# RWKV scan of a hybrid encoder layer: masks applied in place, and another order of the work inside a chunk step

## The chip, the core and the metric

The kernel runs on one core of a Trainium2 chip. The metric is the device time of one execution in microseconds (us), lower is better. Three timed executions of the kernel before took 3808.92, 3808.95 and 3813.78 us (median 3808.95). A core has five engines that run side by side, each through its own queue in order: TensorE (PE, matrix products into PSUM), VectorE (DVE), ScalarE (ACT), GpSimd (POOL) and SyncE (SP, here only DMA issues). They wait for one another through semaphores.

## The reference

The program is one encoder layer for a prompt of 256 tokens and a sample of 1024 tokens: a SwiGLU block, a token mixing, cross-attention into 256 memory tokens, and a second SwiGLU block, each followed by a layer norm. The token mixing has two groups of heads, gated linear attention and RWKV-7, each in both directions of time. The change touches only the RWKV-7 recurrence:

```
def _rwkv7_scan(r, decay, k, v, kk, a, reverse):
    # S (B, H, N_v, N_k):  S_t = S_{t-1} (diag(w_t) - kk_t^T (a_t * kk_t)) + v_t^T k_t ;  y_t = S_t r_t
    def step(S, inp):
        r_t, w_t, k_t, v_t, kk_t, a_t = inp
        sa = jnp.einsum('bhij,bhj->bhi', S, -kk_t)
        S = (S * w_t[:, :, None, :] + sa[..., None] * (kk_t * a_t)[:, :, None, :]
             + v_t[..., None] * k_t[:, :, None, :])
        y = jnp.einsum('bhij,bhj->bhi', S, r_t)
        return S, y
    _, y = lax.scan(step, zeros, xs, reverse=reverse)

y = _rwkv7_scan(..., reverse=False) + _rwkv7_scan(..., reverse=True)      # 8 heads of 64, float32
```

## The kernel before

The scan (`rwkv_scan_phase`) cuts the 1280 tokens into N = 20 chunks of C = 64 tokens, 4 of the prompt and 16 of the sample, and walks them once. In step m direction 0 takes chunk m and direction 1 the mirrored chunk of the same sequence. Eight heads lie as 4 pairs (index q), the two heads of a pair (index s) on the lower and the upper 64 partitions. A chunk's tokens depend on one another through a triangular 64x64 system per head and direction, and the kernel builds the inverse of that system in levels that double the block size.

For chunk m the work is:

- ACT makes exponentials of the decays (`exponentials`, lines 1555 and 1556), POOL multiplies them into four operands per direction (`make`, lines 1378 to 1385), DVE transposes two of these (`turn`, line 1654), and ACT copies the transposes in 16 pieces of 32 partitions into their final order (`rows_out`, line 1565).
- PE turns v (`turn_v`, line 1403) for chunks that no earlier step has turned, which are the chunks of steps 0, 1 and 4 to 11; ACT copies the result (`v_out`, line 1571).
- PE forms two score matrices per direction: `score_b` (line 1415) into the PSUM bank RL of the direction, `score_k` (line 1426) into its bank KB. A bank holds, for every q, 64 columns of one product and 64 of another, side by side.
- DVE masks both products (`strict`, line 1631, and `masks_k`, line 1647), and takes from the first the entries of the lowest level, masks them (line 1638) and transposes them (line 1640): `lower`.
- Level 0 on PE (`raise_level`, lines 1436 and 1442): a product of the masked score with an identity (`stack_ident`) puts the masked score into the left half of bank RL, and the product with the transposed low entries is added to it. Levels 1 to 4: DVE masks and transposes the new entries out of RL, ACT copies the whole matrix out (`raised_out`, line 1579; for levels 1 to 4 it waits until DVE's mask has read it), PE adds the next product.
- The last level works on half blocks: `flip` (line 1450) turns a block by an identity product, DVE copies it (`flipped_out`, line 1659), `last_level` (line 1458) adds the final product, and ACT copies the inverse out (`inverse_out`, line 1586).
- `right_side` (lines 1471, 1473) forms the right side out of v and the state h; ACT copies it (`right_sides`, line 1593).

For the chunk n = m - 1, whose inverse is ready, the same step runs `solve` (line 1482), DVE's `solutions` (u, line 1667), `state` (lines 1493, 1495), DVE's `next_state` (h, lines 1671, 1683), and the answers in four quarters (`answer`, lines 1509 to 1513), which DVE adds to the output (`add_out`, line 1693).

The order is written out by hand, one queue per engine. PE's: solve(n), score_b(m), state(n), then four times a level of m for both directions followed by a quarter of the answers of n, then level 4, right side 0, both flips, right side 1, both last levels, turn_v(m+1), score_k(m+1). ACT's: 16 copies of rows_out, level 1's copies, the exponentials of chunk n+2 for both directions, the copies of levels 2 to 5, right sides, inverse, v. DVE's: solutions, strict, next_state, the levels, flipped_out, add_out, turn and masks_k of the next chunk. SP loads the chunks' inputs (`pack`) about two steps ahead.

Of the kernel before, what the change touches and what calls it, by code (L numbers as in the profile page):

```python
# [20 lines left out]
P = 128  # L21
# [1239 lines left out]
def rwkv_scan_phase(nc, pack_d, out, consts_d, sum_ones, mem, mem_d, bonus, bonus_d):  # L1261

    with ExitStack() as ctx:
# [35 lines left out]
        br_set, kr_set = each("br_set"), each("kr_set")  # L1299
# [15 lines left out]
        flip_bank = lambda i: bank(i)[:, 4 * C:6 * C].rearrange("p (q t) -> p q t", t=C // 2)  # L1315
        LOW = LEVELS - 1

# [75 lines left out]
        def _(pe):  # L1393
# [24 lines left out]
            def score_k(m):  # L1418
                for d in DIRS:
                    pe.wait_ge(made[d], 4 * m + 4)  # L1420
                    if m:
                        pe.wait_ge(kr_set[d], m)
                    flat = ar[d][m % 2].rearrange("p q a t -> p q (a t)")
                    for q in QS:
                        for s in HEADS:
                            mm = nc.tensor.matmul(bank(KB[d])[own(s), q * P:(q + 1) * P], k[d][own(s), q], flat[own(s), q], start=True, stop=True)
                    mm.then_inc(scored_k[d], 1)

            def raise_level(m, level):
                for d in DIRS:  # L1430
                    now_r = br[d][m % 2][:, :, 0]
                    if level == 0:
                        pe.wait_ge(br_set[d], m + 1)
                        pe.wait_ge(n_set[d], LOW * m + 1)
                        for s in HEADS:
                            nc.tensor.matmul(left(RL[d])[own(s)], stack_ident[own(s)], now_r[own(s)], start=True, stop=True)
                    else:
                        pe.wait_ge(r_set[d], LOW * m + level)
                    pe.wait_ge(nt_set[d], LOW * m + level + 1)
                    for q in QS:  # L1440
                        for s in HEADS:
                            mm = nc.tensor.matmul(left(RL[d])[own(s), q], n_t[d][own(s), q], now_r[own(s), q],  # L1442
                                                  start=False, stop=True, skip_group_check=True)
                    mm.then_inc(raised[d], 1)

            def flip(m, d):
                pe.wait_ge(r_set[d], LOW * (m + 1))
                for q in QS:
                    for s in HEADS:
                        mm = nc.tensor.matmul(flip_bank(RL[d])[quadrant(s, 1 - d), q], br[d][m % 2][quadrant(s, d), q, 0, part(1 - d)],  # L1450
                                              stack_ident[quadrant(s, d), part(d)], start=True, stop=True)
                mm.then_inc(flipped[d], 1)

            def last_level(m, d):
                pe.wait_ge(last_set[d], m + 1)
                for q in QS:
                    for s in HEADS:
                        mm = nc.tensor.matmul(left(RL[d])[quadrant(s, d), q, part(1 - d)], n_last[d][quadrant(s, 1 - d), q],
                                              br[d][m % 2][quadrant(s, 1 - d), q, 0, part(1 - d)],
                                              start=False, stop=True, skip_group_check=True)  # L1460
                mm.then_inc(x_done[d], 1)
# [57 lines left out]
            score_k(0)  # L1519
# [24 lines left out]

        @block.scalar
        def _(act):
            def exponentials(m):
                for d in DIRS:
                    act.wait_ge(loaded[m % 2][d], 64 * (m // 2 + 1))
                    if m:  # L1550
                        act.wait_ge(made[d], 4 * m)
                        if m >= 2:
                            act.wait_ge(edge_set, 2 * (m - 1))
                    g = pack[d][m % 2][:, :, G_COL + d * (C + 1):G_COL + (d + 1) * (C + 1)]
                    nc.scalar.activation(grown[d][m % 2][:], g, ACT.Exp, scale=DECAY_UNIT).then_inc(exps[d], 1)
                    nc.scalar.activation(decayed[d][:], g, ACT.Exp, scale=-DECAY_UNIT).then_inc(exps[d], 1)
# [16 lines left out]
            def raised_out(m, level):  # L1573
                for d in DIRS:
# [4 lines left out]
                    nc.scalar.copy(br[d][m % 2][:, :, 0], left(RL[d])).then_inc(r_set[d], 1)  # L1579

            def inverse_out(m):
                for d in DIRS:
# [3 lines left out]
                    nc.scalar.copy(x_t[d][:], left(RL[d])).then_inc(x_set[d], 1)  # L1586
# [8 lines left out]
            exponentials(0)  # L1595
            exponentials(1)
            v_out(0)
            for n in range(-1, N):
                m = n + 1
                if m < N:  # L1600
                    for d in DIRS:
                        for s in HEADS:
                            rows_out(m, d, s)
                    raised_out(m, 1)
                    if n >= 0 and n + 2 < N:
                        exponentials(n + 2)
# [3 lines left out]
                    raised_out(m, 5)  # L1610
                    right_sides(m)
                    inverse_out(m)
# [4 lines left out]
        def _(dve):  # L1617
# [7 lines left out]
            def strict(m):  # L1625
                for d in DIRS:
# [5 lines left out]
                    lower(m, 0, d)  # L1632

            def lower(m, level, d):
                if level:
                    dve.wait_ge(raised[d], LOW * m + level)
                now_r = left(RL[d]) if level else pairs(RL[d])[:, :, 0]
                nc.vector.tensor_tensor(n_sb[d][:], now_r, each_q(mask("level", d, level)), ALU.mult).then_inc(n_set[d], 1)
# [61 lines left out]
            for n in range(-1, N):  # L1700
# [5 lines left out]
                if n >= 0:  # L1706
                    next_state(n)
# [632 lines left out]
```

## Time and profile before

| | |
|---|---|
| time of the profiled execution | 3806.89 us |
| its span, first to last instruction | 3805.1 us |
| median of the three timed runs | 3808.95 us (3808.92 to 3813.78) |
| PE busy over the span | 3526.8 us (93%) |
| DVE, ACT, POOL busy | 1883.9 us (50%), 1013.5 (27%), 170.3 (4%) |
| mean granted TensorE clock | 0.967 of full speed |

Busy shares are over the whole program, most of which is dense products outside the scan. "Matmul" rows stand under PE, the loads of their stationary operand under PEld; a float32 product of 64x64 is listed as two of each. In a timeline row the first number is the start, the second the length from the first to the last instruction of the row, xN how many instructions it merges, and in square brackets how long the engine had been idle and what released it ("issue": it waited for nothing that the profile shows).

### The profile page before, as it was taken

The page shows a single profiled execution, that of the slowest core. Times are in us where ns is not written, and L with a number is a line of the kernel's source. Part 1 is how long each engine was busy: PE and PEld are TensorE (multiplying, and loading weights), DVE is VectorE, ACT ScalarE, POOL GpSimd, SP SyncE. Part 2 cuts the span into 40 slices and gives each one's busy share as a digit, 9 for nine tenths or more (in the row PEclk, how much of TensorE's full clock was granted, in tenths as well). Part 3 has the DMA queues.
Part 4 walks back from the last instruction along what each step waited for, and adds up shares of the span by engine and source line. Part 5 has one row for each costly group of instructions (what it writes and reads, how often), then busy time and mean ns, then how long its engine had stood idle before and what let it go on. Part 6 is the DMA issues. An engine that isn't in the chain of part 4 may idle for free. (4 is left out here: it accounts for less than half of the span.)

```text
span 3805.1 us, 65895 instructions
## 1 busy us (share of the span) xinstructions
PE 3526.8 (93%) x27384; PEld 3004.2 (79%) x27384; DVE 1883.9 (50%) x2785; ACT 1013.5 (27%) x1600; POOL 170.3 (4%) x326
## 2 busy tenths in 40 slices
PE   8999999999799993789999899799979999999997
PEld 7888888887677882779997688688858888888885
DVE  5444544444655304767776343313264445445446
ACT  2111111110433214456665621223141111111102
POOL 0000000000000000432221000000000000000000
PEclk9999999999899996889999999899989999999998
DMA  3100100010235422033333231001011001000101
GB/s 118 49 33 33 48 34 33 33 39 1 95 106 138 134 76 95 1 106 96 91 97 121 100 133 39 28 28 34 28 38 40 33 33 50 33 33 33 50 6 56
DMA packets 86120, 225.67 MB, mean 59 GB/s; under 512 B 6576, under 2 KB 55344, under 8 KB 79664
## 3 DMA queue, kind: packets, MB, share of 16 engines
q1 hardware_dynamic: 80944, 210.91, 16.8%
q10 hardware_dynamic: 4992, 12.06, 0.8%
q8 instruction: 145, 2.38, 0.3%
q14 instruction: 39, 0.32, 0.0%
HBM read 176.07 MB, written 46.87 MB: 59 GB/s over the span
## 5 line engine op out<-in xcount | busy, mean ns | idle before, releaser
L289 DVE TENSOR_TENSOR main_acc<-main_acc,ffn_psum 128x512 f32<-128x512 f32 (+1 forms) x1056 | 617.7, 598 | 853.4 <-PE ffn_psum L205 852.8
L194 PE MATMUL ffn_psum<-x_xh,ffn_wi_h 128*128 128x512 f32 (+1 forms) x2112 | 525.5, 357 | 30.2 <-DVE ffn_wi_l L278 18.2
L194 PE MATMUL ffn_psum<-x_xl,ffn_wi_h 128*128 128x512 f32 (+1 forms) x2112 | 525.2, 357 | 0.0
L194 PE MATMUL ffn_psum<-x_xh,ffn_wi_l 128*128 128x512 f32 (+1 forms) x2112 | 525.1, 357 | 0.0
L194 PEld LDWEIGHTS ffn_psum<-x_xh,ffn_wi_h 128*128 128x128 f32 x2112 | 372.8, 188 | 98.1 <-DVE ffn_wi_l L278 18.6
L194 PEld LDWEIGHTS ffn_psum<-x_xl,ffn_wi_h 128*128 128x128 f32 x2112 | 349.6, 188 | 61.2
L194 PEld LDWEIGHTS ffn_psum<-x_xh,ffn_wi_l 128*128 128x128 f32 x2112 | 349.9, 188 | 60.6
L205 PE MATMUL ffn_psum<-ffn_hid_h,ffn_wo_h 128*128 128x512 f32 (+1 forms) x1056 | 380.4, 360 | 12.5 <-DVE ffn_hid_l L297 10.0
L205 PE MATMUL ffn_psum<-ffn_hid_h,ffn_wo_l 128*128 128x512 f32 (+1 forms) x1056 | 377.7, 358 | 0.0
L205 PE MATMUL ffn_psum<-ffn_hid_l,ffn_wo_h 128*128 128x512 f32 (+1 forms) x1056 | 376.7, 357 | 0.0
L249 ACT CAST ffn_hid_h<-ffn_hid 128x1280 fp32r<-128x1280 f32 x44 | 55.6, 1265 | 1065.7 <-DVE ffn_hid L295 1065.7
L205 PEld LDWEIGHTS ffn_psum<-ffn_hid_h,ffn_wo_h 128*128 128x128 f32 x1056 | 198.8, 188 | 62.5 <-DVE main_acc L289 11.8
L205 PEld LDWEIGHTS ffn_psum<-ffn_hid_h,ffn_wo_l 128*128 128x128 f32 x1056 | 199.0, 188 | 31.5
L205 PEld LDWEIGHTS ffn_psum<-ffn_hid_l,ffn_wo_h 128*128 128x128 f32 x1056 | 199.2, 189 | 16.6
L1044 PE MATMUL mixin_psum<-x_xh,mixin_w_h 128*128 128x512 f32 (+1 forms) x648 | 186.2, 396 | 14.6 <-DVE mixin_w_l L1179 14.6
L245 ACT ACTIVATE ffn_hid<-ffn_psum 128x1280 f32<-128x1280 f32 x44 | 54.6, 1242 | 511.7 <-PE ffn_psum L194 511.7
L1044 PE MATMUL mixin_psum<-x_xl,mixin_w_h 128*128 128x512 f32 (+1 forms) x648 | 162.0, 358 | 0.0
L1044 PE MATMUL mixin_psum<-x_xh,mixin_w_l 128*128 128x512 f32 (+1 forms) x648 | 161.9, 358 | 0.0
L1044 PEld LDWEIGHTS mixin_psum<-x_xh,mixin_w_h 128*128 128x128 f32 x648 | 113.2, 189 | 55.2 <-issue 23.0
L1442 PE MATMUL rws_psum<-rws_br,rws_n_t 64*64 64x64 f32 x3200 | 131.7, 223 | 12.6 <-DVE rws_n_t L1640 3.6
L1442 PEld LDWEIGHTS rws_psum<-rws_br,rws_n_t 64*64 64x64 f32 x3200 | 118.3, 137 | 28.1 <-ACT rws_br L1579 21.6
L1565 ACT COPY rws_rows<-rws_bk_t 32x256 f32<-32x256 f32 x320 | 128.6, 402 | 7.4
(297 smaller groups left out, 5307.0 us busy)
## 6 DMA issues: line engine op xcount, KB each, us to landing
ffn_w_raw_in<-ffn_w_in_dram SPq DMA_DIRECT2D x44, 1024.0 KB, 5.2
rws_pack<-pack SPq DMA_DIRECT2D x160, 225.0 KB, 3.2
ffn_w_raw_out<-ffn_w_out_dram SPq DMA_DIRECT2D x44, 512.0 KB, 3.6
mixin_w_raw<-mix_w_in_dram SPq DMA_DIRECT2D x27, 512.0 KB, 3.6
pack<-mixin_pack SPq DMA_DIRECT2D x4, 2580.0 KB, 15.8
fin_raw<-ca_w_kv_dram SPq DMA_DIRECT2D x16, 512.0 KB, 3.6
pack<-mixin_pack SPq DMA_DIRECT2D x4, 1920.0 KB, 12.5
proj<-mixin_low ACTq DMA_DIRECT2D x12, 640.0 KB, 3.0
```

The source lines that it names most:

```text
L194: mm = nc.tensor.matmul(ps[:, at + c * BANK:at + c * BANK + tn], w[:, slot, cols], x[:, k, t0:t0 + tn], start=(k == 0 and j == 0), stop=(k ...
L205: mm = nc.tensor.matmul(ps[:, at:at + tn], w[:, slot, o * P:(o + 1) * P], h[:, t0:t0 + tn], start=(j == 0), stop=(j == 2))
L245: nc.scalar.activation(hid[:], ps[:, gate_at:gate_at + T], ACT.Silu).then_inc(silu_done, 1)
L249: nc.scalar.copy(hid_h[:], hid[:]).then_inc(hid_high, 1)
L289: nc.vector.tensor_tensor(acc[:, o, t0:t0 + tn], acc[:, o, t0:t0 + tn], ps[:, at:at + tn], ALU.add).then_inc(added, 1)
L1044: mm = nc.tensor.matmul(slot(n)[:, t0:t0 + tn], w[:, n % 2, k * P:(k + 1) * P], x[:, k, t0:t0 + tn], start=(k == 0 and j == 0), stop=(k == ...
L1442: mm = nc.tensor.matmul(left(RL[d])[own(s), q], n_t[d][own(s), q], now_r[own(s), q], start=False, stop=True, skip_group_check=True)
L1565: nc.scalar.copy(rows[d][m % 2][quadrant(s, j), :, :, part(i)], bk_t[d][quadrant(s, i), :, :, part(j)]).then_inc(rows_set[d], 1)
```

## The change

1. The identity products of level 0 are gone. `score_b` sets the start flag only on the first pair, so that later products add to what stands in the bank. After DVE has read bank RL for `strict` and for level 0's low entries, it multiplies the first product of every pair by the mask in place, in PSUM (`seeded`), and level 0's product is added to that. All levels now work on that place (`raw_r`), every second 64 columns of the bank, instead of its left half; `flip` uses the place beside it.
2. On PE, `raise_level` and `score_k` take one direction at a time. A quarter of the answers stands between the two directions of each of levels 0 to 3. `score_k(m+1, 0)` stands between the directions of level 4, `score_k(m+1, 1)` between the flips and the last levels. Both right sides follow the last levels, and `turn_v(m+1)` ends the step.
3. On ACT, the exponentials of chunk n+2 are split: direction 0 ahead of level 1's copies, direction 1 behind them. The inverse is copied ahead of the right sides.
4. On DVE, `next_state(n)` moves from ahead of level 1 to behind level 4, ahead of `flipped_out`.

```diff
@@ PE
-                            mm = nc.tensor.matmul(bank(RL[d])[own(s), q * P:(q + 1) * P], b[d][own(s), q], flat[own(s), q], start=True, stop=True)
+                            mm = nc.tensor.matmul(bank(RL[d])[own(s), q * P:(q + 1) * P], b[d][own(s), q], flat[own(s), q],
+                                                  start=(q == 0), stop=True, skip_group_check=True)
...
-            def raise_level(m, level):
-                for d in DIRS:
-                    now_r = br[d][m % 2][:, :, 0]
-                    if level == 0:
-                        pe.wait_ge(br_set[d], m + 1)
-                        pe.wait_ge(n_set[d], LOW * m + 1)
-                        for s in HEADS:
-                            nc.tensor.matmul(left(RL[d])[own(s)], stack_ident[own(s)], now_r[own(s)], start=True, stop=True)
...
+            def raise_level(m, level, d):
+                now_r = br[d][m % 2][:, :, 0]
+                if level == 0:
+                    pe.wait_ge(br_set[d], m + 1)
+                    pe.wait_ge(seeded[d], m + 1)
+                    pe.wait_ge(n_set[d], LOW * m + 1)
+                else:
+                    pe.wait_ge(r_set[d], LOW * m + level)
+                pe.wait_ge(nt_set[d], LOW * m + level + 1)
+                for q in QS:
+                    for s in HEADS:
+                        mm = nc.tensor.matmul(raw_r(RL[d])[own(s), q], n_t[d][own(s), q], now_r[own(s), q],
+                                              start=False, stop=True, skip_group_check=True)
+                mm.then_inc(raised[d], 1)
...
                 for level in range(4):
                     if more:
-                        raise_level(m, level)
+                        raise_level(m, level, 0)
                     if n >= 0:
                         answer(n, level // 2, level % 2)
+                    if more:
+                        raise_level(m, level, 1)
                 if more:
-                    raise_level(m, 4)
-                    right_side(m, 0)
+                    raise_level(m, 4, 0)
+                    if m + 1 < N:
+                        score_k(m + 1, 0)
+                    raise_level(m, 4, 1)
                     flip(m, 0)
                     flip(m, 1)
-                    right_side(m, 1)
+                    if m + 1 < N:
+                        score_k(m + 1, 1)
                     last_level(m, 0)
                     last_level(m, 1)
+                    right_side(m, 0)
+                    right_side(m, 1)
                     if m + 1 < N:
                         turn_v(m + 1)
-                        score_k(m + 1)
@@ ACT
+                    if n >= 0 and n + 2 < N:
+                        exponentials(n + 2, 0)
                     raised_out(m, 1)
                     if n >= 0 and n + 2 < N:
-                        exponentials(n + 2)
+                        exponentials(n + 2, 1)
...
+                    inverse_out(m)
                     right_sides(m)
-                    inverse_out(m)
@@ DVE
                     nc.vector.tensor_tensor(br[d][m % 2][:], pairs(RL[d]), each_q(both_of("kr_mask", d)), ALU.mult).then_inc(br_set[d], 1)
                     lower(m, 0, d)
+                    dve.wait_ge(n_set[d], LOW * m + 1)
+                    dve.wait_ge(br_set[d], m + 1)
+                    nc.vector.tensor_tensor(raw_r(RL[d]), raw_r(RL[d]), each_q(both_of("kr_mask", d)[:, 0]), ALU.mult).then_inc(seeded[d], 1)
...
                 if more:
                     strict(m)
-                if n >= 0:
-                    next_state(n)
                 if more:
                     for d in DIRS:
                         lower(m, 1, d)
...
                         lower(m, 4, d)
+                if n >= 0:
+                    next_state(n)
+                if more:
                     flipped_out(m)
```

## Rows read from the trace of the kernel before

**Rows 1.** Windows: stretch, length, busy time per engine (instructions), granted clock, DMA share, GB/s.
```profile
1677.88:2062.86 384.98, 370.37 (x10714) 349.66 (x10712) 282.33 (x643) 242.00 (x655) 101.01 (x180) 1.00 0.34 97
1716.83:1737.21 20.38, 19.91 (x591) 18.86 (x588) 14.98 (x35) 12.93 (x36) 5.62 (x10) 1.00 0.29 78
1924.34:1943.79 19.45, 18.98 (x560) 17.93 (x557) 14.99 (x36) 12.59 (x34) 5.61 (x10) 1.00 0.30 88
```

**Rows 2.** Waits over the scan: who waited for whom, us in total, times, longest.
```profile
PEld rws_psum L1458 <- issue: 2.6, 5, 0.8
```

**Rows 3.** Timeline of ACT over one step that turns v.
```profile
1860.44 0.65 ACT L1571 COPY rws_v_rows<-rws_psum 128x256 f32<-128x256 f32 x2 [0.59 <-PE rws_psum L1403]
1860.97 6.80 ACT L1565 COPY rws_rows<-rws_bk_t 32x256 f32<-32x256 f32 x16
1869.31 0.37 ACT L1579 COPY rws_br<-rws_psum 128x256 f32<-128x256 f32 x1 [1.53 <-DVE rws_n_sb L1638]
...
1870.49 0.42 ACT L1555 ACTIVATE rws_grown<-rws_pack 128x260 f32<-128x260 f32 x1
...
1871.13 0.41 ACT L1555 ACTIVATE rws_grown<-rws_pack 128x260 f32<-128x260 f32 x1
...
1878.15 0.37 ACT L1593 COPY rws_rhs<-rws_psum 128x256 f32<-128x256 f32 x1 [0.56 <-PE rws_psum L1473]
...
1882.25 0.65 ACT L1571 COPY rws_v_rows<-rws_psum 128x256 f32<-128x256 f32 x2 [0.59 <-PE rws_psum L1403]
```

**Rows 4.** Timeline of DVE in the same step.
```profile
1864.55 0.69 DVE L1631 TENSOR_TENSOR rws_br<-rws_psum,rws_consts 128x512 f32<-128x512 f32 x1 [0.46 <-PE rws_psum L1415]
...
1865.98 0.65 DVE L1631 TENSOR_TENSOR rws_br<-rws_psum,rws_consts 128x512 f32<-128x512 f32 x1
...
1867.37 0.65 DVE L1671 TENSOR_TENSOR rws_h_sum<-rws_h,rws_psum 128x512 f32<-128x512 f32 x1
...
1868.86 0.42 DVE L1638 TENSOR_TENSOR rws_n_sb<-rws_psum,rws_consts 128x256 f32<-128x256 f32 x1
...
1869.68 0.39 DVE L1638 TENSOR_TENSOR rws_n_sb<-rws_psum,rws_consts 128x256 f32<-128x256 f32 x1
...
1870.62 0.42 DVE L1638 TENSOR_TENSOR rws_n_sb<-rws_psum,rws_consts 128x256 f32<-128x256 f32 x1
```

**Rows 5.** Timeline of PE's weight loads in the same step.
```profile
1862.23 0.13 PEld L1482 LDWEIGHTS rws_psum<-rws_rhs,rws_x_t 64*64 64x64 f32 x1
...
1866.86 0.19 PEld L1436 LDWEIGHTS rws_psum<-rws_br,rws_consts 64*64 64x64 f32 x2
...
1867.76 0.19 PEld L1436 LDWEIGHTS rws_psum<-rws_br,rws_consts 64*64 64x64 f32 x2
...
1869.87 0.57 PEld L1442 LDWEIGHTS rws_psum<-rws_br,rws_n_t 64*64 64x64 f32 x16 [0.26 <-ACT rws_br L1579]
1870.66 0.57 PEld L1442 LDWEIGHTS rws_psum<-rws_br,rws_n_t 64*64 64x64 f32 x16 [0.22 <-ACT rws_br L1579]
1871.12 0.23 PEld L1509 LDWEIGHTS rws_psum<-rws_ar,rws_h 64*64 64x64 f32 x4
...
1876.93 0.23 PEld L1471 LDWEIGHTS rws_psum<-rws_v_rows,rws_kr 64*64 64x64 f32 x4
...
1878.04 0.49 PEld L1450 LDWEIGHTS rws_psum<-rws_consts,rws_br 32*32 32x32 f32 x32
...
1881.05 1.01 PEld L1403 LDWEIGHTS rws_psum<-rws_consts,rws_pack 64*64 64x64 f32 x32
1881.98 1.73 PEld L1426 LDWEIGHTS rws_psum<-rws_ar,rws_bk 64*64 64x64 f32 x32
```

**Rows 6.** Timeline of POOL in the same step: the last operand of direction 0.
```profile
1875.31 0.69 POOL L1385 TENSOR_TENSOR rws_ar<-rws_pack,rws_decayed 128x256 f32<-128x256 f32 x1
```

**Rows 7.** Timeline of PE's weight loads in the scan's first step.
```profile
1662.90 1.78 PEld L1442 LDWEIGHTS rws_psum<-rws_br,rws_n_t 64*64 64x64 f32 x32 [2.94 <-ACT rws_br L1579]
```

**Rows 8.** Window over the stretch behind that wait, columns as in rows 1.
```profile
1662.10:1668.90 6.80, 5.52 (x94) 5.20 (x96) 3.79 (x9) 2.49 (x7) 0.00 (x0) 0.50 0.27 85
```

More of the change, by code:

```diff
@@ L1314, in rwkv_scan_phase @@
         part = lambda i: slice(i * (C // 2), (i + 1) * (C // 2))
-        flip_bank = lambda i: bank(i)[:, 4 * C:6 * C].rearrange("p (q t) -> p q t", t=C // 2)
+        flip_bank = lambda i: pairs(i)[:, :, 1, part(0)]
         LOW = LEVELS - 1
+        raw_r = lambda i: pairs(i)[:, :, 0]
         def chunk_of(m):
@@ L1429, in raise_level, with score_k @@
-            def raise_level(m, level):
-                for d in DIRS:
-                    now_r = br[d][m % 2][:, :, 0]
-                    if level == 0:
-                        pe.wait_ge(br_set[d], m + 1)
-                        pe.wait_ge(n_set[d], LOW * m + 1)
-                        for s in HEADS:
-                            nc.tensor.matmul(left(RL[d])[own(s)], stack_ident[own(s)], now_r[own(s)], start=True, stop=True)
[L1437 to L1444, printed above, removed]
+            def score_k(m, d):
+                pe.wait_ge(made[d], 4 * m + 4)
+                if m:
+                    pe.wait_ge(kr_set[d], m)
+                flat = ar[d][m % 2].rearrange("p q a t -> p q (a t)")
+                for q in QS:
+                    for s in HEADS:
+                        mm = nc.tensor.matmul(bank(KB[d])[own(s), q * P:(q + 1) * P], k[d][own(s), q], flat[own(s), q], start=True, stop=True)
+                mm.then_inc(scored_k[d], 1)
@@ L1457, in last_level @@
                     for s in HEADS:
-                        mm = nc.tensor.matmul(left(RL[d])[quadrant(s, d), q, part(1 - d)], n_last[d][quadrant(s, 1 - d), q],
+                        mm = nc.tensor.matmul(raw_r(RL[d])[quadrant(s, d), q, part(1 - d)], n_last[d][quadrant(s, 1 - d), q],
                                               br[d][m % 2][quadrant(s, 1 - d), q, 0, part(1 - d)],
@@ L1518, in _ @@
             turn_v(0)
-            score_k(0)
+            score_k(0, 0)
+            score_k(0, 1)
             for n in range(-1, N):
@@ L1529, in _, with exponentials @@
                     if more:
[L1530 removed]
+                        raise_level(m, level, 0)
                     if n >= 0:
                         answer(n, level // 2, level % 2)
+                    if more:
+                        raise_level(m, level, 1)
                 if more:
[L1534 to L1535 removed]
+                    raise_level(m, 4, 0)
+                    if m + 1 < N:
+                        score_k(m + 1, 0)
+                    raise_level(m, 4, 1)
                     flip(m, 0)
                     flip(m, 1)
[L1538 removed]
+                    if m + 1 < N:
+                        score_k(m + 1, 1)
                     last_level(m, 0)
                     last_level(m, 1)
+                    right_side(m, 0)
+                    right_side(m, 1)
                     if m + 1 < N:
                         turn_v(m + 1)
[L1543 removed]
         @block.scalar
         def _(act):
[L1547 to L1556, printed above, removed]
+            def exponentials(m, d):
+                act.wait_ge(loaded[m % 2][d], 64 * (m // 2 + 1))
+                if m:
+                    act.wait_ge(made[d], 4 * m)
+                    if m >= 2:
+                        act.wait_ge(edge_set, 2 * (m - 1))
+                g = pack[d][m % 2][:, :, G_COL + d * (C + 1):G_COL + (d + 1) * (C + 1)]
+                nc.scalar.activation(grown[d][m % 2][:], g, ACT.Exp, scale=DECAY_UNIT).then_inc(exps[d], 1)
+                nc.scalar.activation(decayed[d][:], g, ACT.Exp, scale=-DECAY_UNIT).then_inc(exps[d], 1)
             def rows_out(m, d, s):
@@ L1578, in raised_out @@
                         act.wait_ge(n_set[d], LOW * m + level + 1)
-                    nc.scalar.copy(br[d][m % 2][:, :, 0], left(RL[d])).then_inc(r_set[d], 1)
+                    nc.scalar.copy(br[d][m % 2][:, :, 0], raw_r(RL[d])).then_inc(r_set[d], 1)
             def inverse_out(m):
@@ L1585, in inverse_out @@
                         act.wait_ge(u_done[d], m)
-                    nc.scalar.copy(x_t[d][:], left(RL[d])).then_inc(x_set[d], 1)
+                    nc.scalar.copy(x_t[d][:], raw_r(RL[d])).then_inc(x_set[d], 1)
             def right_sides(m):
@@ L1593, in right_sides @@
                     nc.scalar.copy(rhs[d][:], left(ST[d])).then_inc(rhs_set[d], 1)
-            exponentials(0)
-            exponentials(1)
+            for m in range(2):
+                for d in DIRS:
+                    exponentials(m, d)
             v_out(0)
@@ L1636, in lower @@
                     dve.wait_ge(raised[d], LOW * m + level)
-                now_r = left(RL[d]) if level else pairs(RL[d])[:, :, 0]
-                nc.vector.tensor_tensor(n_sb[d][:], now_r, each_q(mask("level", d, level)), ALU.mult).then_inc(n_set[d], 1)
+                nc.vector.tensor_tensor(n_sb[d][:], raw_r(RL[d]), each_q(mask("level", d, level)), ALU.mult).then_inc(n_set[d], 1)
                 dve.wait_ge(n_set[d], LOW * m + level + 1)
```

13 lines of the change are left out of this document (4 added, 9 removed).

## The prediction

> **What bounds the kernel now.** I began with the busy times by slice. The change touches only the RWKV scan, so I looked at that stretch by windows [rows 1]: 19 chunk steps, from one step's u to the next, take 384.98 us, 20.26 each, and PE is busy for 370.37 of them, DVE for 282.33, ACT for 242.00, at the full granted clock (1.00). PE looks like the bound, but busy time doesn't tell whose queue is waited for, so I read one step's timeline engine by engine (ACT [rows 3], DVE [rows 4], PE's weight loads [rows 5]). The reader is to see three things there.
>
> First, PE goes from one piece to the next with pauses of a few tenths, and some pauses are no wait at all but "issue": [rows 2] is one of three such rows, 11 pauses and 5.9 us together. A step without one takes 20.38 us where v is turned for the next chunk (8 of the steps from n = 1 to 18) and 19.45 where it is not (10 of them) [rows 1]. 8 x 20.38 + 11 x 19.45 is 377.0, so the pauses and the like make 8.0 of the 384.98 us.
>
> Second, DVE holds up level 1: `next_state` runs from 1867.37 to the mask of level 1 at 1868.86 [rows 4], though level 0's product for direction 0 was loaded by 1867.76 [rows 5].
>
> Third, ACT. Its queue is served in order. It copies the turned v at 1860.44, then makes 16 copies of `rows_out` without a pause (6.80 us from 1860.97), and only behind them stands the copy of level 1, at 1869.31, for which ACT had waited 1.53 us [rows 3]. These 1.53 us are all the room that the 6.80 us of copies have.
>
> **What one level costs.** From the start of ACT's level copy to PE's loads 0.56 us (1869.31 to 1869.87); from loads to DVE's mask 0.75 (to 1870.62); from mask to ACT's copy 0.45 (1868.86 to 1869.31) [rows 3 to 5]. One direction therefore needs 1.76 us a level. On PE, 16 loads of a level take 0.46 (1870.66 to 1871.12), so a quarter of the answers (24 loads) takes 0.70 and a right side (32 loads) 0.93. Mask and transpose hold DVE for 0.82 (1868.86 to 1869.68). A score takes 0.86 a direction (1.73 for two), flips 0.25 a direction, the last level the same (its matmuls are as many and as large), `turn_v` 0.93 (1881.05 to 1881.98) [rows 4, 5].
>
> **The edits, part by part.** (a) The identity products go. A direction of level 0 took 0.90 us with them (1866.86 to 1867.76) and should take 0.46 [rows 5]: 0.88 us of PE a step. (b) In their place DVE masks the score in place, 128x256, twice a step. No row has DVE writing PSUM. Nearest is the mask into SBUF of that size, 0.42 us [rows 4]; the mask of twice the size, 0.69, is the upper end, 0.3 the lower (a 0.37 us copy on ACT of that size [rows 3], a little less). I take 0.41, 0.82 a step. (c) `next_state`, 1.49 us, leaves the head of level 1 and goes behind level 4, where DVE waits for the flips anyway; who needs its h, the right sides, now comes later still. (d) Fillers between the directions: direction 1's raise waits 0.70 longer. (e) `score_k` moves from the end of the step into level 4 and the flips. Its operands come from POOL: direction 0's last one ended at 1876.00, 4.87 us after the second exponentials began (1871.13) [rows 3, 6]; direction 1's two follow after 1.4 us. DVE's masks of it then end ahead of the next solve instead of beside it. (f) The right sides go behind the last level, so `turn_v` is the last thing PE does ahead of the solve. (g) ACT makes the exponentials of direction 0 ahead of level 1's copy instead of behind it: 0.64 us (1870.49 to 1871.13) [rows 3]. Pack loads, the SP queue and POOL need nothing sooner than they have it: the exponentials move by 2.6 us at most, and only the first two chunks' ever waited for a load.
>
> **The new step.** Time runs from A, the start of ACT's copy for level 1, direction 0. PE: raise d0 at 0.56, answers 1.02, raise d1 1.72. Level 2: mask d0 at 1.31, so its raise at 1.31 + 0.45 + 0.56 = 2.32; d1's mask 2.47, raise 3.49, behind answers. Level 3: DVE is free at 3.29, raise d0 4.31; d1's mask 4.24, raise 5.47. Level 4: mask d0 5.06, raise 6.08; `score_k` d0 6.54 to 7.40; mask d1 6.22, raise 7.40. d1's result is copied at 8.15, its flip loads at 8.71; `score_k` d1 8.96 to 9.82; last levels to 10.31; right sides to 12.18; `turn_v` to 13.11. (POOL's operands: the second exponentials begin at 0.66, so 5.5 for direction 0 and 7.0 for direction 1, both in time.)
>
> Now ACT: v's copy starts 1.20 us after `turn_v` (1881.05 to 1882.25), at 13.38; `rows_out` 0.53 later (1860.44 to 1860.97), 13.91 to 20.71; exponentials to 21.35; there the next A begins [rows 3, 5]. Where no v is turned, ACT goes on from the second right side's copy (1.22 after that side's start, 1876.93 to 1878.15): 11.25 + 1.22 + 0.37 = 12.84, and A comes at 20.28.
>
> When is that copy due? The solve starts at 13.11; the first mask of `strict` 2.32 later (1862.23 to 1864.55) [rows 4, 5]. Each direction holds DVE for 1.43 (1864.55 to 1865.98) + 0.41 for the new mask, so level 1's mask comes 2.32 + 2 x 1.84 = 6.00 after the solve and the copy is due at 13.11 + 6.45 = 19.56. ACT is 1.79 us late. (Without v: the solve of d1 waits some 0.36 for its right side; due at 18.99, late by 1.29.) The change takes away the cover of ACT's 6.80 us: `score_k` stood beside them and now stands before them, and 0.64 us more is put in front. So (a) and (c) free PE and DVE for nothing, and (b) costs nothing even at 0.69: all of it lies in front of the wait for ACT. The step is 21.35 against 20.38, +0.97, and 20.28 against 19.45, +0.83. That is 8 x 0.97 + 10 x 0.83 = 16.1 us; the first step and the last, which have no such neighbour, are counted at nothing. The issue pauses, 8.0 us, are hidden where they fall between 13.11 and 21.35, where PE is ahead of ACT (0.39 of the step): 0.39 x 8.0 = -3.1. Sum: +13.0.
>
> **The clock.** PE will stand still from the end of raise 0 d1 (19.11 + 0.15 + 0.46 = 19.72) to 21.91: 2.2 us, without v 1.7. The nearest row is the scan's first step, where ACT is late in the same place: PE waits 2.94 us, its next 32 loads take 1.78 us instead of 2 x 0.46, and the granted clock is 0.50 (1.2 GHz) for the 6.80 us after [rows 7, 8]; pauses under 0.8 us left it at 1.00 [rows 1, 2]. At 0.50 the PE work of a level, 2 x 0.46 + 0.70 = 1.62, takes 3.1 against a level of about 1.9: 1.2 us more a level, 2.6 for 6.80 us, 1.3 for half of that. Bounds: no step, 0, and all 18, 47 us. I take five at 1.6: +8.
>
> The Trainium skill speaks against the change here: its page "TensorE: Matmul & The Clock Gate", section "HAM oscillation", describes kernels whose PE waits once in every pass of a loop and is throttled anew in each. By that rule every step would lose; by the row alone it is open, since 1.7 and 2.2 us lie between a pause that cost nothing and a wait that cost the clock. It is a rival below.
>
> Sum: 3806.89 us for the profiled execution (span 3805.1) + 13 + 8 = 3828; the median of the runs shown, 3808.95, is 2.06 above that execution, so 3830.
>
> **Rivals.** (1) Faster: ACT is not late. The price is the step as PE and DVE would have it: due at 19.56 against 20.38 (-0.82), 18.99 against 19.45 (-0.46): 8 x 0.82 + 10 x 0.46 = 11, so 3798. It decides at 0.8 us of lateness in a step with v: under that the step is shorter than before. For it: I have 1.79 and 1.29, from a chain of some 25 additions. Against: ACT's room is 1.53, and moves (c), (e) and (g) alone take 0.6, 1.7 and 0.64 of it. (2) No difference: lateness about half of mine and the pauses all hidden (16 - 8, and 0.4 less a step, -7): 3810. (3) The clock falls in nearly every step: 18 x 1.6 to 2.6 = 29 to 47, so 3851 to 3869. For it: [rows 7, 8] and the rule; against: the waits are shorter. (4) The change takes no work off at all, because the two masks in PSUM cost what the identity products did (0.88 us a step, against my 0.82): then too they stand in front of the wait for ACT, and the time is the forecast's; only past 1.29 us a step more would they be seen.
>
> **Chances.** Forecast 0.60 (its own range 3815 to 3845); rival 1 0.13, rival 2 0.14, rival 3 0.12, the rest 0.01. About 0.2% (7.6 us) is what a measurement of this kernel can tell from no change: faster 0.13, same 0.15, slower 0.72. The range that leaves out 2 in 10 goes from 3803 to 3852.
>
> **What would show it.** ACT's wait for DVE ahead of level 1's copy should be gone in every step, `rows_out` and one direction's exponentials should run straight into it, and PE's load for level 1 should wait some 2 us for ACT, DVE's mask of level 2 behind it. The lines of the identity product should be missing and the new mask should take 0.3 to 0.7 us. Steps should be 21.4 and 20.3 us long. I am wrong if ACT still waits there, or if steps are under 20.4 with v and 19.5 without; the clock term is wrong if the scan's clock stays at 1.00, or is at 0.50 after each of those waits.

## The result and the profile after

The change takes 3825.82 us (median of 6 runs, 3820.15 to 3830.03) against 3811.44 (3808.92 to 3813.78) for the kernel before: ratio 1.0038, 95% interval 1.0025 to 1.0051, 14.4 us slower. Run again beside other kernels it gave 1.0043 (1.0030 to 1.0057). The profiled execution is the slowest of its six, 3830.03 us, span 3828.3. Against before's it differs by +19.9 us from the first u of the scan to the last, -1.3 ahead of them, and +4.6 behind them, in phases that the change doesn't touch.

Windows of the kernel after, columns as in [rows 1]: the 19 steps, one step with v, the next such step, 3.4 us inside a later one, and a step without v.

```profile
1676.56:2081.44 404.88, 360.90 (x10568) 344.07 (x10564) 299.72 (x681) 242.31 (x659) 100.88 (x180) 0.97 0.32 93
1740.46:1761.84 21.38, 18.91 (x584) 18.16 (x580) 15.72 (x36) 13.14 (x37) 5.60 (x10) 1.00 0.32 90
1761.84:1784.64 22.80, 20.59 (x584) 19.73 (x580) 15.99 (x37) 13.21 (x37) 5.59 (x10) 0.93 0.28 85
1814.90:1818.30 3.40, 3.40 (x72) 3.40 (x70) 2.35 (x6) 1.12 (x3) 3.40 (x7) 0.50 0.50 152
1999.84:2020.02 20.18, 18.19 (x546) 17.30 (x546) 15.85 (x36) 12.51 (x35) 5.61 (x10) 1.00 0.30 85
```

PE is busy for 9.5 us less than in [rows 1], and the scan is 19.9 us longer: the bound has left PE. A step with v takes 21.38 us instead of 20.38, and 1.41 us more where the granted clock falls to 0.50 (1.2 GHz), as in the fourth row. That happens in five of the 18 full steps (at 1685.2, 1770.6, 1814.9, 1859.3 and 1903.7), some 7.1 us together at that price. A sixth fall, at 2077.8, lies in the last step, which prepares no further chunk. A step without v takes 20.18 us instead of 19.45.

ACT over the start of one step with v, answering [rows 3]:

```profile
1805.55 0.65 ACT L1577 COPY rws_v_rows<-rws_psum 128x256 f32<-128x256 f32 x2 [0.56 <-PE rws_psum L1404]
1806.08 6.80 ACT L1571 COPY rws_rows<-rws_bk_t 32x256 f32<-32x256 f32 x16
1812.91 0.42 ACT L1561 ACTIVATE rws_grown<-rws_pack 128x260 f32<-128x260 f32 x1
1813.24 0.41 ACT L1562 ACTIVATE rws_decayed<-rws_pack 128x260 f32<-128x260 f32 x1
1813.55 0.63 ACT L1585 COPY rws_br<-rws_psum 128x256 f32<-128x256 f32 x2
```

Read it for what is missing. The wait of 1.53 us in [rows 3] is gone: level 1's copy (L1585) has no bracket, and both directions' copies stand in one row, since both masks were long done. DVE in the same step [rows 4]:

```profile
1807.36 0.69 DVE L1640 TENSOR_TENSOR rws_br<-rws_psum,rws_consts 128x512 f32<-128x512 f32 x1 [0.46 <-PE rws_psum L1416]
...
1808.78 0.40 DVE L1644 TENSOR_TENSOR rws_psum<-rws_psum,rws_consts 128x256 f32<-128x256 f32 x1
1809.09 0.67 DVE L1640 TENSOR_TENSOR rws_br<-rws_psum,rws_consts 128x512 f32<-128x512 f32 x1
...
1810.81 0.41 DVE L1649 TENSOR_TENSOR rws_n_sb<-rws_psum,rws_consts 128x256 f32<-128x256 f32 x1
...
1814.69 0.42 DVE L1649 TENSOR_TENSOR rws_n_sb<-rws_psum,rws_consts 128x256 f32<-128x256 f32 x1 [2.05 <-PE rws_psum L1441]
```

L1644 is the new mask in PSUM. Level 1's mask starts at 1810.81, so ACT could have copied at 1811.26 (0.45 behind it, [rows 3, 4]) and did at 1813.55: 2.29 us late. PE's weight loads: the solve that opens this step, the same level, then that level in a step without v [rows 5, 7]:

```profile
1805.28 1.02 PEld L1482 LDWEIGHTS rws_psum<-rws_rhs,rws_x_t 64*64 64x64 f32 x32
...
1813.96 0.54 PEld L1441 LDWEIGHTS rws_psum<-rws_br,rws_n_t 64*64 64x64 f32 x16 [2.41 <-ACT rws_br L1585]
...
1815.27 1.83 PEld L1441 LDWEIGHTS rws_psum<-rws_br,rws_n_t 64*64 64x64 f32 x32
...
1945.68 0.54 PEld L1441 LDWEIGHTS rws_psum<-rws_br,rws_n_t 64*64 64x64 f32 x16 [1.93 <-ACT rws_br L1585]
```

PE stands for 2.41 us where it used to go on after 0.26. The 32 loads at 1815.27 take 1.83 us, as the 1.78 of [rows 7]: the half clock. The group of the new mask over the scan (busy us, mean ns of one):

```profile
L1644 DVE TENSOR_TENSOR rws_psum<-rws_psum,rws_consts 128x256 f32<-128x256 f32 x40 | 16.0, 401 | 0.0
```

### The profile page after: what moved, and what is told of

Same layout as the page of the kernel before. It is cut to its first block and busy times, and to the rows that moved or that the text cites. A ratio compares the mean times of both kernels' runs of the same rounds, so it can differ in the third digit from the quotient of the medians.

```text
span 3828.3 us, 65734 instructions
## 1 busy us (share of the span) xinstructions
PE 3520.5 (92%) x27224; PEld 3000.4 (78%) x27224; DVE 1902.1 (50%) x2825; ACT 1012.5 (26%) x1600; POOL 170.2 (4%) x326
```

## The experiments

The theory to test: the step is set by ACT's queue (v's copies, 16 row copies, one direction's exponentials, then level 1's copy), so whatever PE and DVE save is spent waiting for it. Each kernel was timed in five rounds beside the kernel before, and each ratio is to that. Where scans are compared, a window from the first u to the last of the kernel's own profile is meant, 384.98 us before and 404.88 after.

**1. Both exponentials behind level 1's copy again** (ACT's queue shorter by 0.64 us there).

```diff
-                    if n >= 0 and n + 2 < N:
-                        exponentials(n + 2, 0)
                     raised_out(m, 1)
                     if n >= 0 and n + 2 < N:
+                        exponentials(n + 2, 0)
                         exponentials(n + 2, 1)
```

> Edit (g) undone in the changed kernel: both directions' exponentials stand behind ACT's copies of level 1 again. Theory (ACT's queue is late at level 1, by 1.79 us with v and 1.29 without, and every us put ahead of that copy is paid): A comes 0.64 us earlier, but both exponentials now hold level 2's copy back by about 0.2 us, so some 0.45 us a step over 18 steps, -8 us, and shorter waits of PE, so fewer drops of the clock, 0 to -7: 3811 to 3818 beside 3826 for the changed kernel. Rival (the step is bound by PE's new order, direction 1 held up by the fillers, and ACT's wait is only a symptom): no gain, 3826, or slower because level 2 is held up, 3830.

Measured: 3813.87 us, ratio 1.0013 (1.0004 to 1.0022). Steps without a pause are 20.89 and 19.69, down by 0.49 each. The first load of level 1 waits less (1.78 us in most steps with v, 1.29 without, for 2.41 and 1.93), and no clock drop is left between the first step and 2061:

```profile
1826.85 0.54 PEld L1441 LDWEIGHTS rws_psum<-rws_br,rws_n_t 64*64 64x64 f32 x16 [1.78 <-ACT rws_br L1585]
```

An ACT piece of 0.64 us, moved, is worth some 10 us, the drops that went with it included: ACT's queue is on the path.

**2. A quarter of the row copies moved** behind level 5's copies, where ACT waits.

```diff
-                    for d in DIRS:
-                        for s in HEADS:
-                            rows_out(m, d, s)
+                    rows_out(m, 0, 0)
+                    rows_out(m, 0, 1)
+                    rows_out(m, 1, 0)
...
                     raised_out(m, 5)
+                    rows_out(m, 1, 1)
```

> The changed kernel with four of ACT's sixteen rows_out copies (direction 1, second head) moved behind level 5's copies, where ACT waits 1.9 us for the last level. Theory: ACT's copy of level 1 comes 1.70 us earlier, so steps with v shrink by 1.70 to 19.7 and those without by about 1.2 to 19.0, where DVE and PE bound them: 8 x 1.70 + 10 x 1.2 = -26, and the clock no longer falls, -7: 3793, faster than the kernel before by 0.4%. PE's wait for ACT at level 1 goes to some tenths of a us. Rival (PE's order or DVE's added mask bounds the step): under -5, 3821 or more.

Measured: 3794.58 us (3788.26 to 3798.48), ratio 0.9964 (0.9950 to 0.9977): faster than both kernels. ACT, and PE's first load of level 1 one step later:

```profile
1814.83 5.10 ACT L1571 COPY rws_rows<-rws_bk_t 32x256 f32<-32x256 f32 x12
1819.96 0.42 ACT L1561 ACTIVATE rws_grown<-rws_pack 128x260 f32<-128x260 f32 x1
...
1820.60 0.62 ACT L1585 COPY rws_br<-rws_psum 128x256 f32<-128x256 f32 x2
```
```profile
1841.02 0.54 PEld L1441 LDWEIGHTS rws_psum<-rws_br,rws_n_t 64*64 64x64 f32 x16 [0.79 <-ACT rws_br L1585]
```

The block is 1.70 us shorter (5.10 against 6.80), steps come down by 1.56 and 1.57, to 19.82 and 18.61, and the scan to 371.73 us. The work that the change removes is real; it had only been behind the wrong wait.

**3. The mask in PSUM made twice** (the second multiplies by the same zeros and ones).

```diff
+                    nc.vector.tensor_tensor(raw_r(RL[d]), raw_r(RL[d]), each_q(both_of("kr_mask", d)[:, 0]), ALU.mult).then_inc(once[d], 1)
+                    dve.wait_ge(once[d], m + 1)
                     nc.vector.tensor_tensor(raw_r(RL[d]), raw_r(RL[d]), each_q(both_of("kr_mask", d)[:, 0]), ALU.mult).then_inc(seeded[d], 1)
```

> The changed kernel with the mask in PSUM applied twice (the values are the same, the mask is of zeros and ones): 2 x 0.40 us more of DVE a step. Theory (the masks stand in front of the wait for ACT, with 1.29 to 1.79 us of room): no longer, 3826, or up to 7 us shorter because PE's wait gets shorter and the clock falls less often. Rival (DVE's work in strict is on the path): 19 x 0.8 = +15, 3841.

Measured: 3830.02 us, ratio 1.0059 (1.0045 to 1.0073). In the profile steps are 21.37 and 20.17 as before the edit, five clock drops, scan 404.79. The doubled mask is hidden behind ACT; PE's pause is only cut in two:

```profile
1812.40 0.68 PE L1441 MATMUL rws_psum<-rws_br,rws_n_t 64*64 64x64 f32 x16 [0.64 <-DVE rws_psum L1646]
...
1814.40 0.93 PE L1441 MATMUL rws_psum<-rws_br,rws_n_t 64*64 64x64 f32 x16 [1.32 <-ACT rws_br L1585]
```

The median is 0.16 to 0.2% above the change's. The intervals overlap, the profile shows nothing for it, and it stays open.

**4. PE given work in its pause**: a quarter of the answers computed two more times there, so that 1.4 us of the 2.4 are filled.

```diff
                 for level in range(4):
+                    if n >= 0 and level == 1:
+                        answer(n, 0, 0)
+                        answer(n, 0, 0)
```

> The changed kernel with the first quarter of the answers computed three times instead of once, the two repeats ahead of level 1 (same inputs, same place, same values): 1.4 us of PE work in the 2.2 us in which PE waits for ACT. Theory (part of the loss is the granted clock falling to 0.50 after that wait): the scan's clock stays at 1.00 behind the first step, steps are 21.4 and 20.2 us every time, five drops of 1.4 us go: -7, 3819, and the runs spread less. Rival (the clock costs nothing beside the wait for ACT, PE's work is the bound): no gain, or +1.4 x 18 = +25, 3851.

Measured: 3824.07 us (3823.91 to 3825.35), ratio 1.0045 (1.0031 to 1.0058). Its scan, and its first load of level 1:

```profile
1678.15:2077.62 399.47, 379.98 (x11474) 362.67 (x11468) 299.00 (x681) 241.88 (x659) 100.81 (x180) 1.00 0.33 94
```
```profile
1813.35 0.54 PEld L1441 LDWEIGHTS rws_psum<-rws_br,rws_n_t 64*64 64x64 f32 x16 [1.00 <-ACT rws_br L1588]
```

With 19 us more PE work no step is longer (21.37 and 20.17), and no clock drop is left: ACT sets the step, and PE's long wait had brought the drops. The gain was overestimated. The profiled scan is 5.4 us shorter than after's, but the median isn't lower. Pauses may take part of it: beyond 8 x 21.37 + 11 x 20.17 = 392.8 the scan holds 6.6 us of them, against 4.8 in after's (404.88 - 393.0 - 7.1). But the same sum for the change's second profile (5) gives 1.9, so one execution's pauses say little, and why the median isn't lower stays open.

**5. The change again**, unedited, beside 6 to 8.

> The changed kernel itself, unedited, to have it on the same chip as the three that follow: 1.0038 times the kernel before, as in its first runs. It also shows how far its runs spread: by the theory the granted clock falls in a changing number of steps, so more than the kernel before.

Measured: 3823.56 us (3819.43 to 3829.16), ratio 1.0043 (1.0030 to 1.0057). Its profiled scan is 401.96 us with again five drops, +17.0 on before, and what follows the scan is as before to 0.3 us: the 4.6 us there in after's profile are that execution's own.

**6. The new orders with the identity products** (no masks in PSUM).

```diff
+                    for s in HEADS:
+                        nc.tensor.matmul(left(RL[d])[own(s)], stack_ident[own(s)], now_r[own(s)], start=True, stop=True)
...
-                    nc.vector.tensor_tensor(raw_r(RL[d]), raw_r(RL[d]), each_q(both_of("kr_mask", d)[:, 0]), ALU.mult).then_inc(seeded[d], 1)
```

> Edit (a, b) undone, all new orders kept: identity products instead of the masks in PSUM. Theory: both stand in front of the wait for ACT (level 1's second mask would come at 20.98 of the step, ACT's second copy at 21.66), so the time is the changed kernel's, ratio 0.998 to 1.002 to it, steps 21.4 and 20.2. Rival (the 0.88 us of PE a step are a gain that another part eats): slower than the changed kernel by 15 us.

Measured: 3819.29 us, ratio 1.0029 (1.0017 to 1.0041). Its scan, and its first load of level 1:

```profile
1678.58:2074.70 396.12, 368.40 (x10713) 345.79 (x10708) 288.42 (x643) 242.04 (x659) 101.04 (x180) 1.00 0.33 95
```
```profile
1813.66 0.54 PEld L1440 LDWEIGHTS rws_psum<-rws_br,rws_n_t 64*64 64x64 f32 x16 [1.54 <-ACT rws_br L1583]
```

Steps are 21.37 and 20.17, after's to 0.01 us: part 1 bought nothing. The 0.88 us of identity products only shorten PE's wait, from 2.41 to 1.54, and at that no clock drop is left in the scan. The scan is 396.12 - 384.98 = 11.1 us longer than before's, from the orders alone.

**7. The new state ahead of level 1 again.**

```diff
                 if more:
                     strict(m)
+                if n >= 0:
+                    next_state(n)
...
-                if n >= 0:
-                    next_state(n)
-                if more:
                     flipped_out(m)
```

> Edit (c) undone: DVE's next_state (1.49 us) ahead of level 1 again, as in the kernel before. Theory: hidden in steps with v (1.79 us of room), 0.2 us over the room of 1.29 in those without: +2 us to the changed kernel, at most +4. Rival (DVE bounds level 1): +0.9 to +1.5 us a step, +17 to +28.

Measured: 3828.99 us, ratio 1.0059 (1.0046 to 1.0073). That is 5.4 us above 5, more than the 4 allowed for, though the intervals overlap. In the profile steps are 21.37 and 20.17 and the scan is 404.54, with five drops in the full steps, so the place of the state shows in no step, and the 5.4 us stay open. Level 1's mask is later by the state's two operations, and still ahead of ACT:

```profile
1811.10 0.67 DVE L1682 TENSOR_TENSOR rws_h_sum<-rws_h,rws_psum 128x512 f32<-128x512 f32 x1
...
1812.61 0.42 DVE L1649 TENSOR_TENSOR rws_n_sb<-rws_psum,rws_consts 128x256 f32<-128x256 f32 x1
```

**8. `score_k` at the end of the step again**, as cover for the row copies.

```diff
                     raise_level(m, 4, 0)
-                    if m + 1 < N:
-                        score_k(m + 1, 0)
                     raise_level(m, 4, 1)
...
                         turn_v(m + 1)
+                        score_k(m + 1, 0)
+                        score_k(m + 1, 1)
```

> Edit (e) undone: both score_k of the next chunk behind turn_v again, so that ACT's rows_out run beside them. Theory: A comes at 20.8 in steps with v and 19.7 in those without, where the copy is due at 20.7 and 19.8: 0.6 and 0.45 us a step less, -9 us, and PE no longer waits long enough for the clock to fall, -2 to -7: ratio to the kernel before 1.000 to 1.001, PE's wait for ACT at level 1 a few tenths. Rival (the fillers in level 4 and the flips are worth what they fill, 1.7 us of PE a step): slower than the changed kernel by 10 us or more.

Measured: 3812.19 us, ratio 1.0009 (1.0000 to 1.0018), scan 390.96 us, steps down to 20.52 and 19.29. PE's wait at level 1 is 0.65 us:

```profile
1873.41 0.54 PEld L1441 LDWEIGHTS rws_psum<-rws_br,rws_n_t 64*64 64x64 f32 x16 [0.65 <-ACT rws_br L1583]
```

Moving this one cover undid 0.86 and 0.89 us of a step: of the moves undone here it was the dearest. (The fillers between the directions and the right sides behind the last level were not undone by themselves.)

**9. Four more row copies spread**, on top of 2: those of direction 1's first half, one each between the two directions' copies of levels 2 to 5 (`rows_piece` makes one of the copies of `rows_out`; the edit is shown against 2).

```diff
...
                     nc.scalar.copy(br[d][m % 2][:, :, 0], raw_r(RL[d])).then_inc(r_set[d], 1)
+                    if d == 0 and level >= 2:
+                        rows_piece(m, 1, 0, (level - 2) // 2, (level - 2) % 2)
...
-                    rows_out(m, 1, 0)
```

> The rows split of e2_rows_split, and four more of ACT's sixteen one-row copies of the level's first group moved out of the block: twelve... that is four copies (direction 0's second half stays out of it) are put one each between the two directions' copies of levels 2, 3, 4 and 5, so that 8 copies stand in one block ahead of level 1's copy instead of 12 (4 x 0.425 = 1.7 us less). Theory (in e2 ACT is still late at level 1's copy by 0.73 us in a step with v's copies and about 0.2 without): that lateness goes, 0.73 x 9 + 0.2 x 10 = 8.6 us at most, so 6 to 8 us under e2, ratio 0.9943 to 0.9950 to the kernel before. Rival (PE's own stream or DVE's chain already sets e2's step): the time of e2, ratio 0.996 to 0.997. Second rival (a copy of 0.43 between two level copies makes the later direction's copy late on PE): 4 x 0.43 = 1.7 us a step at most, ratio up to 1.004.

(The four copies are direction 1's first half; the remark on direction 0 in the expectation is mistaken.) Measured: 3791.63 us (3788.26 to 3794.53), ratio 0.9961 (0.9947 to 0.9974). Its ACT, ahead of level 1, and behind the first of the four:

```profile
1857.44 0.41 ACT L1562 ACTIVATE rws_decayed<-rws_pack 128x260 f32<-128x260 f32 x1
1859.22 0.37 ACT L1591 COPY rws_br<-rws_psum 128x256 f32<-128x256 f32 x1 [1.38 <-DVE rws_n_sb L1657]
...
1861.32 0.40 ACT L1577 COPY rws_rows<-rws_bk_t 32x256 f32<-32x256 f32 x1
1862.16 0.37 ACT L1591 COPY rws_br<-rws_psum 128x256 f32<-128x256 f32 x1 [0.44 <-DVE rws_n_sb L1657]
```

ACT is no longer late; it waits 1.38 us for DVE. But the time is that of 2, and the scan only 2.2 us shorter (369.58): the 6 to 8 us were not there. The second rival doesn't explain it: behind each of the four spread copies ACT still waits in this step (0.44, 1.32, 0.18 and 0.54 us). Once ACT is out of the way PE and DVE set the step.

**10. Part 1 alone**, on the order of before: no identity products, the masks in PSUM (the edit is shown against the kernel before).

```diff
-                        for s in HEADS:
-                            nc.tensor.matmul(left(RL[d])[own(s)], stack_ident[own(s)], now_r[own(s)], start=True, stop=True)
...
+                    nc.vector.tensor_tensor(raw_r(RL[d]), raw_r(RL[d]), each_q(both_of("kr_mask", d)[:, 0]), ALU.mult).then_inc(seeded[d], 1)
```

> The first part of the change alone (no identity products, masks in place in PSUM) on the order of work of the kernel before. Theory (DVE's two extra masks stand ahead of level 1's mask and push it by 0.82 to 0.86 us, and PE, which came to that level with nothing to spare, waits there for the copy behind it): what PE saves in identity products is given back, and up to 0.86 us a step on top, so between no change and +16 us, ratio 1.000 to 1.004. Rival (PE's stream sets the step, the identity products are 0.88 us of it): -0.88 x 19 = -17 us, ratio 0.9955.

Measured: 3821.34 us, ratio 1.0036 (1.0022 to 1.0050): alone it costs as much as the whole change. DVE, ACT and PE's loads in one step, to be held against [rows 3 to 5]:

```profile
1872.36 0.69 DVE L1636 TENSOR_TENSOR rws_br<-rws_psum,rws_consts 128x512 f32<-128x512 f32 x1 [0.45 <-PE rws_psum L1416]
...
1873.78 0.40 DVE L1640 TENSOR_TENSOR rws_psum<-rws_psum,rws_consts 128x256 f32<-128x256 f32 x1
...
1875.50 0.40 DVE L1640 TENSOR_TENSOR rws_psum<-rws_psum,rws_consts 128x256 f32<-128x256 f32 x1
...
1877.32 0.42 DVE L1645 TENSOR_TENSOR rws_n_sb<-rws_psum,rws_consts 128x256 f32<-128x256 f32 x1
```
```profile
1877.77 0.37 ACT L1582 COPY rws_br<-rws_psum 128x256 f32<-128x256 f32 x1 [1.64 <-DVE rws_n_sb L1645]
```
```profile
1878.34 0.57 PEld L1441 LDWEIGHTS rws_psum<-rws_br,rws_n_t 64*64 64x64 f32 x16 [1.09 <-ACT rws_br L1582]
```

Here it is DVE that is late. ACT waits 1.64 us for it, where it waited 0.98 in most steps with v before (as in 11's second fence), and PE waits too. From the first mask of `strict` to level 1's mask DVE takes 4.96 us (1872.36 to 1877.32) against 4.31 before (1864.55 to 1868.86), +0.65, and the shortest step without v is 20.11 against 19.45, +0.66. PE's 0.88 us saved a step turn into a wait of 1.09, where it was 0.26.

**11. The row copies split in the kernel before.**

```diff
-                    for d in DIRS:
-                        for s in HEADS:
-                            rows_out(m, d, s)
+                    rows_out(m, 0, 0)
+                    rows_out(m, 0, 1)
+                    rows_out(m, 1, 0)
...
                     raised_out(m, 5)
+                    rows_out(m, 1, 1)
```

> The kernel before with its sixteen one-row copies split as in e2_rows_split (12 in their old place, 4 behind level 5's copies), nothing of the change in it. Theory (in the kernel before ACT has 1.53 us to spare at level 1's copy, so the block of copies is not on the path there): no change, ratio 0.999 to 1.001. Rival (the block costs in both kernels, and the gain of e2 over the kernel before is the split's own): ratio 0.992 to 0.996.

Measured: 3805.51 us, ratio 0.9997 (0.9988 to 1.0006). ACT's wait ahead of level 1 grows by nearly what the block lost, from 0.98 us in the same step of the kernel before (second fence) to 2.53, which is 1.55 of the 1.70 us:

```profile
1878.01 5.10 ACT L1565 COPY rws_rows<-rws_bk_t 32x256 f32<-32x256 f32 x12
1885.65 0.37 ACT L1579 COPY rws_br<-rws_psum 128x256 f32<-128x256 f32 x1 [2.53 <-DVE rws_n_sb L1639]
```
```profile
1890.56 0.37 ACT L1579 COPY rws_br<-rws_psum 128x256 f32<-128x256 f32 x1 [0.98 <-DVE rws_n_sb L1638]
```

So 2's gain isn't the split's own: the split pays only where the change has made ACT late.

**12. The new orders, the identity products and the split.** The edits of 6 and 2 together.

> The change's orders with the identity products put back, and the rows split of e2_rows_split. Theory (with ACT out of the way DVE's masks of 0.80 us and PE's identity products of 0.88 us a step buy and cost nearly the same, because both end before the same copy): within 5 us of e2, ratio 0.995 to 0.998. Rival (once ACT is not late PE's stream sets the step and the identity products come back in full): 0.88 x 19 = 17 us above e2, ratio 1.000 to 1.001.

Measured: 3801.21 us, ratio 0.9980 (0.9971 to 0.9989). Its scan:

```profile
1677.14:2056.51 379.37, 370.62 (x10714) 348.79 (x10708) 287.06 (x643) 244.71 (x659) 100.34 (x180) 1.00 0.34 99
```

It is 7.6 us longer than 2's 371.73, between the theory's 5 and the rival's 17. With ACT's block split the masks win by 0.4 us a step on average (7.6 / 19), not by the 0.88 that they take off PE. Pause-free steps tell why: with v they differ by 0.25 us (20.07 against 19.82), without by 0.75 (19.36 against 18.61). In 2 ACT is still a little late, and PE's first load of level 1 mostly waits 0.84 us for it with v and 0.35 without; with the identity products it waits under 0.1.

The ratios together:

| | rows in one block | rows split |
|---|---|---|
| order of before, identity products | 1 | 0.9997 (11) |
| order of before, masks in PSUM | 1.0036 (10) | not run |
| new orders, identity products | 1.0029 (6) | 0.9980 (12) |
| new orders, masks in PSUM (the change) | 1.0038, again 1.0043 (5) | 0.9964 (2), 0.9961 (9) |

## Why the prediction held

**ACT's queue becomes late at level 1: shown.** The rows of after have the predicted form, and moving 0.64 us (1), 1.70 us (2) or the cover (8) moves the step. Forecast steps of 21.35 and 20.28 against 21.38 and 20.18. From the solve to the copy ACT was forecast to take 8.24 us (13.11 to 21.35); it took 8.27 (1805.28 to 1813.55). The lateness is 2.29 where I had 1.79, since DVE reaches level 1's mask 5.53 us behind the solve (1805.28 to 1810.81), not 6.00: the first mask of `strict` starts 2.08 us behind the solve, not 2.32, and a new mask holds DVE's queue for 0.31 us (1808.78 to 1809.09), not 0.41. That lengthens PE's wait (2.41 and 1.93, forecast 2.2 and 1.7) but not the step, which ACT alone sets. One reading was off: the 1.53 us of [rows 3] were not ACT's room in most steps. Ahead of that copy PE had paused in `score_k` ("issue", 0.39 us, at 1860.97), so DVE came late; in steps without a pause there ACT waited 0.98 us where it had copied v and 1.28 where not. The times that are summed don't use the 1.53; only the argument against rival 1 does, and it gets stronger.

**The pauses are hidden in part: in size.** Queue and pauses together were forecast at +13.0. The scans less their drops give 19.9 - 7.1 = 12.8 after, 17.0 - 7.1 = 9.9 in 5 and 11.1 in 6. The 12.8 still holds the sixth drop: the last step takes 20.21 us in after's profile and 18.66 in 5's, so about 11.3 without it.

**The masks in PSUM and the freed work bring nothing either way: shown for the change.** The mask took 0.40 us (forecast 0.41); doubled it shows in no step (3), and without part 1 the steps are the same (6). So rival 4's premise is near the truth, and its time couldn't tell it apart. That this holds only while ACT is late, I had said; that part 1 alone would cost the whole 14 us (10), I had not asked. Two queues, DVE's by part 1 and ACT's by parts 2 and 3, were each made late by themselves, and the losses don't add: 10 costs 14 us, 6 costs 11, and both 14 to 16, because a late DVE is hidden behind a later ACT.

**The clock: the price near the one taken, the number by luck.** Five drops in the full steps at 1.41 us came, in both profiled executions, against five at 1.6: 7.1 us for 8. But no row gave the five; it was taken between bounds of 0 and 18, so that it came out is luck. The Trainium skill's "TensorE: Matmul & The Clock Gate", section "HAM oscillation", has a kernel whose wait throttles PE in every pass. Its waits are given there as some 3 to 5 us, longer than the 2.41 here, so that every step would lose, as I took the page to say, is more than it says of such a wait. Here it was, from 1770.6 to 1903.7 in after's profile, every second step, so rival 3's 29 to 47 us did not come. In the median the drops weigh less than in the profiles, as 4 shows; how many a run without a profile has isn't known.

**The sum.** 3828 was forecast for the profiled execution and 3830.03 came, with 4.6 us from behind the scan that don't belong to the change. The median is 4.2 us below that execution, not 2 above it, so the 3830 of the forecast is 4.2 us high. Of the rivals, 1 (ACT not late) fails on the missing wait, 2 (half as late) on the steps, 3 on the clock rows.

## What to carry to other kernels

Before moving work off an engine that looks full, list for each in-order queue how long it waits just ahead of the critical piece, in several steps and not in one: ACT's room was 0.98 or 1.28 us in most, and a few moves, each sensible for PE or DVE, spent it. When a change removes work and the time grows, look for a copy that used to wait and no longer does; then shorten what stands ahead of it. And test parts together as well as alone: part 1 reads as a loss alone, as nothing in the change, and as a gain of 6 to 8 us once ACT's block is split.

## What the runs showed of the hardware

- A DVE multiply of 128x256 float32 in place in PSUM takes 0.40 us (401 ns, mean of 40), no more than the masks from PSUM into SBUF beside it (0.39 to 0.42 in [rows 4] and the rows above). The next instruction started 0.31 us behind its start (1808.78 to 1809.09).
- PE waits of 2.13 to 2.55 us at level 1 were followed by a granted clock of 0.50 in five steps of eight (after and 5 alike); waits of 1.93 (after), 1.78 (1), 1.54 (6) and 1.00 us (4) in the same place by none. But in 3, two waits in a row of 0.64 and 1.32 us were still followed by five falls, in 7 a wait of 1.97 by one, and 8 had four such stretches of 3.4 us in its scan (from 1713.5, 1734.0, 1904.6 and 1925.1) with no wait for ACT over 0.7 us near them, so the length of one wait doesn't settle it.
- Filling a pause with useless PE work kept the clock up and gained nothing in the median; shortening ACT's block, the cause of the pause, gained 29 us (3823.6 in 5 to 3794.6 in 2).
